# A two-layer decoder step on one core: the order of the first loads, and which half of an expert's second weight chunk is split ahead of the expert's results

### What does this kernel compute?

```python
def _mixer(x, pos, k_pos, past_k, past_v, conv_prev, h0, layer, w_in, ...):
    q, k, v, z, xbc, dt = jnp.split(x @ w_in, IN_SPLITS, axis=-1)
    q = _rope(q...); k = _rope(k...)
    ...
    dt = jax.nn.softplus(dt + dt_bias)
    a_head = -jnp.exp(a_log)
    ...

def _swiglu(x, w_gu, w_down):
    g, u = jnp.split(x @ w_gu, 2, axis=-1)
    return (jax.nn.silu(g) * u) @ w_down

def _moe(x, w_router, w_exp_gu, w_exp_down):
    logits = x @ w_router
    top_v, top_i = lax.top_k(logits, TOP_K)
    gates = jax.nn.softmax(top_v, axis=-1)
    gate = jnp.sum(jax.nn.one_hot(top_i, N_EXPERTS) * gates[..., None], axis=-2)
    out = jnp.zeros_like(x)
    for e in range(N_EXPERTS):
        out = out + _swiglu(x, w_exp_gu[e], w_exp_down[e]) * gate[..., e:e + 1]
    return out
```

### Which lines change?

At the start the identity is loaded first and alone, then x, then the columns of q. The other constants and the packed vectors come behind q, the memory rows behind k. The transposes of the vectors and of the memory rows move behind k's products, and two of x's transposed banks are taken by ScalarE instead of VectorE. The thin weights and small vectors are issued by GpSimd, and their waits are split: layer 0's `wdt` and the small vectors on one semaphore, layer 1's `wdt` and the router's weights on another. The products of `dt` stand behind the second tile of q, in both layers. In the expert loop the first half of the next expert's chunk 1 is split ahead of the results, together with chunk 0, and the four scatter pairs follow chunks 1 to 4 instead of 0 to 3. Left out of the diff below are the renamed waits and the placing of two tensors in the shared scratch space.

```diff
--- before.py
+++ after.py
@@ -199,8 +198,10 @@
...
                 add("V" if t == 2 else "A", "tok", c, t)
-                if c == "q" and t == DECODE_FIRST[0]:
+                if c == "q" and t == DECODE_FIRST[1]:
                     add("V", "dt")
+                if l == 0 and c == "k" and t == DECODE_FIRST[-1]:
+                    g += [(("vec",), "V")] + [(("mem", n), "A") for n in range(4)]
         add("V", "acs")
@@ -310,9 +311,12 @@
-    c = [(("x",), 2, "pe", ("xin", 4)), (("mem",), 1, "pe", ("mem", 3))]
+    c = [(("x",), 2, "pe", ("xin", 4))]
     for l in range(L):
-        c += [((l, n), 1, "pe", (l, "tok", n, DECODE_FIRST[-1])) for n in ("q", "k")]
+        c += [((l, "q"), 1, "pe", (l, "tok", "q", DECODE_FIRST[-1]))]
+        c += [((l, "k"), 1, "pe", (l, "tok", "k", DECODE_FIRST[-1]))]
+        if l == 0:
+            c += [(("mem",), 1, "pe", ("mem", 3))]
         c += [((l, "xbc0"), 1, "pe", (l, "xbc", 3)), ((l, "xbc1"), 1, "pe", (l, "xbc", 7))]
@@ -684,25 +689,32 @@
...
         def _(sp):
-            sp.dma_start(const[:], a["consts"]).then_inc(const_landed, 16)
-            for j, (src, r0) in enumerate((
-                    (a["ln_g"].rearrange("l i (k n) -> (l i k) n", n=P), 0),
-                    (a["ln_b"].rearrange("l i (k n) -> (l i k) n", n=P), 48),
-                    (a["ssm_norm_w"].rearrange("l (k n) -> (l k) n", n=P), 96),
-                    (a["attn_norm_w"], 104),
-                    (a["conv_b"].rearrange("l (k n) -> (l k) n", n=P), 106))):
-                sp.dma_start(vraw[r0:r0 + src.shape[0], 0, :], src).then_inc(vecs_landed, 16)
-            sp.dma_start(vraw[0:64, 1, :], a["conv_w"].rearrange("l i (k n) -> (l i k) n", n=P)
-                         ).then_inc(vecs_landed, 16)
+            sp.dma_start(const[:, C_ID:C_ID + P], a["consts"][:, C_ID:C_ID + P]).then_inc(ident_landed, 16)
             s = rg.claim(sp, ("x",))
...
                          ).then_inc(landed[s], 16)
-            s = rg.claim(sp, ("mem",))
-            sp.dma_start(ring[:, s, 0:2048].rearrange("p (t n) -> p t n", t=2),
-                         a["mem_prompt"].rearrange("o (t p) n -> p (o t) n", p=P)).then_inc(landed[s], 16)
-            sp.dma_start(ptab[:], a["page_table"].rearrange("b g -> (b g)").unsqueeze(0)).then_inc(ptab_landed, 16)
+            def first_vectors():
+                sp.dma_start(const[:, C_ID + P:NCONST], a["consts"][:, C_ID + P:NCONST]).then_inc(const_landed, 16)
+                for j, (src, r0) in enumerate((
+                        (a["ln_g"].rearrange("l i (k n) -> (l i k) n", n=P), 0),
+                        (a["ln_b"].rearrange("l i (k n) -> (l i k) n", n=P), 48),
+                        (a["ssm_norm_w"].rearrange("l (k n) -> (l k) n", n=P), 96),
+                        (a["attn_norm_w"], 104),
+                        (a["conv_b"].rearrange("l (k n) -> (l k) n", n=P), 106))):
+                    sp.dma_start(vraw[r0:r0 + src.shape[0], 0, :], src).then_inc(vecs_landed, 16)
+                sp.dma_start(vraw[0:64, 1, :], a["conv_w"].rearrange("l i (k n) -> (l i k) n", n=P)
+                             ).then_inc(vecs_landed, 16)
+            def memory_rows():
+                s = rg.claim(sp, ("mem",))
+                sp.dma_start(ring[:, s, 0:2048].rearrange("p (t n) -> p t n", t=2),
+                             a["mem_prompt"].rearrange("o (t p) n -> p (o t) n", p=P)).then_inc(landed[s], 16)
+                sp.dma_start(ptab[:], a["page_table"].rearrange("b g -> (b g)").unsqueeze(0)).then_inc(ptab_landed, 16)
@@ -724,17 +736,11 @@
...
                 if l == 0:
-                    for i, n in enumerate(("dt_bias", "a_log", "d_skip")):
-                        sp.dma_start(raw8[:, i], a[n].partition_broadcast(P)).then_inc(small_landed, 16)
-                    with nc.allow_non_contiguous_dma(reason="sixteen words"):
-                        for i, n in enumerate(("dt_bias", "a_log")):
-                            sp.dma_start(col8[:, i, :], a[n].rearrange("l h -> h l")).then_inc(small_landed, 16)
-                    sp.dma_start(lraw, a["lambda_params"].partition_broadcast(P)).then_inc(small_landed, 16)
-                    for n in range(L):
-                        sp.dma_start(wdt[:, n], a["w_in"][n, :, 3072:3080].rearrange("(k p) n -> p k n", p=P)
-                                     ).then_inc(small_landed, 16)
-                    sp.dma_start(wr[:], a["w_router"][0].rearrange("(k p) n -> p k n", p=P)).then_inc(small_landed, 16)
-                for key, c0 in (("k", 512), ("xbc0", 2048), ("xbc1", 2560)):
+                    first_vectors()
+                columns((l, "k"), w_in, 512)
+                if l == 0:
+                    memory_rows()
+                for key, c0 in (("xbc0", 2048), ("xbc1", 2560)):
                     columns((l, key), w_in, c0)
@@ -889,6 +895,17 @@
             G.memset(xpad[:, :, 0:3], 0.0).then_inc(buffers_set, 1)
+            def time_step_weights(n, landed_by):
+                pool.dma_start(wdt[:, n], a["w_in"][n, :, 3072:3080].rearrange("(k p) n -> p k n", p=P)
+                               ).then_inc(landed_by, 16)
+            time_step_weights(0, small_landed)
+            for i, n in enumerate(("dt_bias", "a_log", "d_skip")):
+                pool.dma_start(raw8[:, i], a[n].partition_broadcast(P)).then_inc(small_landed, 16)
+            with nc.allow_non_contiguous_dma(reason="sixteen words"):
+                for i, n in enumerate(("dt_bias", "a_log")):
+                    pool.dma_start(col8[:, i, :], a[n].rearrange("l h -> h l")).then_inc(small_landed, 16)
+            pool.dma_start(lraw, a["lambda_params"].partition_broadcast(P)).then_inc(small_landed, 16)
             pool.wait_ge(const_landed, 16)
@@ -918,6 +935,9 @@
...
+                if l == 0:
+                    time_step_weights(1, thin_landed)
+                    pool.dma_start(wr[:], a["w_router"][0].rearrange("(k p) n -> p k n", p=P)).then_inc(thin_landed, 16)
                 copied(pool, (l, "dtb"))
@@ -1174,8 +1194,8 @@
...
                     gate_up(f)
-                    if 2 * f < KT:
-                        scatter_before(f)
+                    if f and 2 * (f - 1) < KT:
+                        scatter_before(f - 1)
                     if f and f % 2 == 0:
@@ -1383,8 +1412,8 @@
...
                         token_major(c, t, first)
-                        if first:
-                            pe.wait_ge(small_landed, 16 * 9)
+                        if c == "q" and t == DECODE_FIRST[1]:
+                            pe.wait_ge(*((thin_landed, 16 * 2) if l else (small_landed, 16 * 7)))
                             bk = turns.open(pe, (l, "dt"))
@@ -1392,8 +1421,12 @@
...
                             full(last)
+                    if l == 0 and c == "k":
+                        vector_columns()
+                        memory_columns()
                 bk = turns.open(pe, (l, "acs"))
+                pe.wait_ge(const_landed, 16)
                 da_ready.wait(pe, l)
@@ -1772,11 +1805,13 @@
...
-            def high_part(e, c, p, after=None):
+            def high_part(e, c, p, halves=(0, 1), after=None):
...
                 for j, h in halves_of(p):
+                    if j not in halves:
+                        continue
                     if after is not None:
@@ -1803,7 +1838,7 @@
                 for p in range(1, NGU + NDN):
-                    high_part(e, c, p)
+                    high_part(e, c, p, (1,) if p == 1 else (0, 1))
                     if p <= NGU and p % 2:
@@ -1817,6 +1852,7 @@
...
                     high_part(e + 1, c, 0, after=e)
+                    high_part(e + 1, c, 1, (0,), after=e)
                 act.wait_ge(dn_done, i * NDN + NDN)
@@ -1893,10 +1930,10 @@
             S.preload_act_table_set(EXP_AND_LN)
-            for n in range(4):
-                copy_out(("mem", n), memT[:, 4 * (n % 2):4 * (n % 2) + 4, (n // 2) * P:(n // 2 + 1) * P],
+            for n in (1, 3):
+                copy_out(("xin", n), xT[:, 4:8, (n // 2) * P:(n // 2 + 1) * P],
                          lambda bk: bk[:].rearrange("p (k n) -> p k n", k=4))
-            act.wait_ge(small_landed, 16 * 9)
+            act.wait_ge(small_landed, 16 * 7)
             step.inc(S.activation(raw8[:, 1], raw8[:, 1], ACT.Exp))
@@ -1926,6 +1963,10 @@
...
                             copy_out((l, "tok", name, t), qk_raw[:, t, 512 * c:512 * (c + 1)], lambda bk: bk[:])
+                    if l == 0 and c == 1:
+                        for n in range(4):
+                            copy_out(("mem", n), memT[:, 4 * (n % 2):4 * (n % 2) + 4, (n // 2) * P:(n // 2 + 1) * P],
+                                     lambda bk: bk[:].rearrange("p (k n) -> p k n", k=4))
                 decays_in.wait(act, l)
@@ -2163,8 +2204,10 @@
...
-            def low_part(e, c, p):
+            def low_part(e, c, p, halves=(0, 1)):
                 for j, h in halves_of(p):
+                    if j not in halves:
```

(57 more changed lines are left out.)

### What did one profiled run look like?

How to read it: one execution, slowest core, us unless ns; L and a number is a source line. 1 busy time by engine, 2 the same in 40 slices (tenths; PEclk the granted TensorE clock), 3 DMA queues, 4 the chain that set the end, 5 groups by cost and what they waited for, 6 DMA issues and landing times.

```text
span 1790.7 us, 23663 instructions
## 1 busy us (share of the span) xinstructions
PE 1743.2 (97%) x8760; PEld 1362.3 (76%) x8760; DVE 1214.5 (68%) x1659; ACT 845.4 (47%) x898; POOL 111.8 (6%) x120
## 2 busy tenths in 40 slices
PE   7999999999999999999999999999999999999998
PEld 4646487689999574558677888888888888888886
DVE  2687635255544287552715989899898989898994
ACT  1122211144442122212204777777777777777774
POOL 0630000000000252000001000000000000000000
PEclk9999999999999999999998999999999999999999
DMA  9556554855424445663672989899998989898980
GB/s 321 189 201 213 217 188 153 287 171 188 166 94 178 156 162 199 218 229 135 242 258 72 349 298 381 335 380 338 372 394 315 392 318 387 320 384 336 379 321 26
DMA packets 218514, 459.32 MB, mean 257 GB/s; under 512 B 10878, under 2 KB 49976, under 8 KB 218422
## 3 DMA queue, kind: packets, MB, share of 16 engines
q1 hardware_dynamic: 212710, 442.63, 68.3%
q0 software_dynamic: 3424, 11.50, 2.0%
q10 hardware_dynamic: 2304, 4.20, 0.6%
HBM read 444.97 MB, written 13.46 MB: 256 GB/s over the span
## 4 chain that ended last, share of the span: by engine, by line
PE 85%; DVE 7%; ACT 4%; issue 1%; DMA 1%; SPq 1%; POOL 0%; ACTq 0%; DVEq 0%; POOLq 0%
PE bank L1228 83%; PE bank L1232 3%; DVE arena L2701 1%; DVE ring_low L2170 1%; ACT high L1784 1%; DMA out<-mem_rows 1%; DVE R L2315 1%; ACT L1784 1%; ACT arena L1855 0%; POOL arena L972 0%; ACT ye_high L1823 0%; ACT SQ L1876 0%; DVE st L2673 0%; DVE st L2594 0%; SPq L734 0%
## 5 line engine op out<-in xcount | busy, mean ns | idle before, releaser
L2170 DVE TENSOR_TENSOR ring_low<-ring,high 128x2048 fp32r<-128x2048 f32 x264 | 598.7, 2288 | 81.3 <-ACT high L1784 80.5
L1784 ACT ACTIVATE high<-ring 128x2048 fp32r<-128x2048 f32 x264 | 505.1, 1918 | 141.8 <-PE bank L1228 137.6
L1228 PE MATMUL bank<-high,xg_high 128*128 128x512 f32 x704 | 278.1, 395 | 7.3 <-DVE ring_low L2170 7.0
L1228 PE MATMUL bank<-ring_low,xg_high 128*128 128x512 f32 x704 | 274.6, 390 | 0.0
L1228 PE MATMUL bank<-high,xg_low 128*128 128x512 f32 x704 | 274.2, 389 | 0.0
L1228 PEld LDWEIGHTS bank<-high,xg_high 128*128 128x128 f32 x704 | 132.2, 188 | 34.7 <-DVE ring_low L2170 8.4
L1228 PEld LDWEIGHTS bank<-ring_low,xg_high 128*128 128x128 f32 x704 | 132.2, 188 | 28.0
L1228 PEld LDWEIGHTS bank<-high,xg_low 128*128 128x128 f32 x704 | 132.3, 188 | 25.7
L1855 ACT ACTIVATE arena<-bank 128x512 f32<-128x512 f32 (+3 forms) x95 | 46.3, 525 | 217.1 <-PE bank L1228 141.5
L1228 PE MATMUL bank<-high,he_high 128*128 128x512 f32 x352 | 140.0, 398 | 0.0
L1228 PE MATMUL bank<-ring_low,he_high 128*128 128x512 f32 x352 | 137.4, 390 | 0.0
(11 more groups left out here) (327 smaller groups left out, 2578.0 us busy)
## 6 DMA issues: line engine op xcount, KB each, us to landing
ring<-in_w_exp_gu SPq DMA_DIRECT2D x176, 1024.0 KB, 9.9
ring<-in_w_exp_down SPq DMA_DIRECT2D x40, 2048.0 KB, 10.5
ring<-in_w_in SPq DMA_DIRECT2D x12, 2048.0 KB, 11.2
ring<-in_w_ffn_gu SPq DMA_DIRECT2D x22, 1024.0 KB, 8.7
ring<-in_w_ckv SPq DMA_DIRECT2D x8, 2048.0 KB, 9.1
ring<-in_cache_mem_k SPq DMA_DIRECT2D x16, 1024.0 KB, 8.1
ring<-in_cache_mem_v SPq DMA_DIRECT2D x16, 1024.0 KB, 6.6
ring<-in_cache_attn_k SPq DMA_DIRECT2D x32, 256.0 KB, 3.9
```

Source lines behind the costliest of these rows:

```text
L1228: return M.matmul(out, lhsT, rhs, start=start, stop=stop)
L1784: S.activation(high_bufs[h % HIGH_BUFS][:], ring[:, s, j * HALF:(j + 1) * HALF], ACT.Copy).then_inc(split_high, 1)
L2170: V.tensor_tensor(ring_low[:, s, part], ring[:, s, part], high_bufs[h % HIGH_BUFS][:], ALU.subtract).then_inc(split_low, 1)
```

### What were the times without the change?

| what | value |
|---|---|
| median time | 1795.13 us |
| the profiled execution: its time | 1792.82 us |
| the profiled execution: its span | 1790.7 us |
| PE busy | 1743.2 us (97%) |
| DVE busy | 1214.5 us (68%) |
| ACT busy | 845.4 us (47%) |
| mean granted TensorE clock | 0.993 |
| PE idle before the expert matmuls `high,xg_high`, ended by DVE `ring_low` | 7.0 us |
| PE idle in the first 60 us until the last thin weights (`wr`) had landed | 0.9 us |
| mean DMA rate over the span | 257 GB/s |

### Did it help?

New time over old: 1.0104, so slower.

The changed kernel takes 1815.21 us, the median of 5 runs (1812.01 to 1816.26), against 1795.72 us before (1794.13 to 1797.69): a ratio of 1.0104, with a 95% interval of 1.0089 to 1.0119. The forecast was 1787.1. The profiled execution after has a span of 1813.0 us, 22.3 more than the 1790.7 before.

A forecast was written before the change was run, and what follows sets the result against it. The prediction followed TensorE: waiting for loads at the start, nearly gapless from q on, with 7 waits of about 1.0 us at changes of expert. Sum: 1795.1 - 5 (start) - 3 (experts) = 1787.1 us, range 1781.5 to 1791.5.

The forecast's parts named there:

- 5 us won at the start: Start: q's earlier landing 6.5 us, less 2.5 for moved transposes, plus 0.9 for a wait gone; about 5 us.
- 3 us in the expert loop: Changes of expert: 0.4 us won an expert, 3 us over 7; the full 7 us only if the new wait is hidden.
- ScalarE's work after the last down product: Change of expert: results 1.27 us, a table load and two high halves of 3.72 keep their length; only the order changes.
- the first low half: Second chunk of the next expert: ready near 1177.9 us, before TensorE needs it at 1178.9.
- The loop's gain of 0.4 us an expert: Change of expert: most of TensorE's 1.00 us wait becomes one of 0.7 us half a chunk later; 0.4 us counted.
- a wait of 0.62 us came half a chunk later (0.7 forecast): Second chunk's second low half: ready near 1182.3 us, wanted by TensorE at 1181.6, so a wait of 0.7 us.
- q was to land near 12 us: Start: q's columns land near 12 us by estimate, some 6.5 us before its first product's former start at 18.53.
- not near 6: Start: x is issued about 2.6 us sooner, so its transposes start near 6 us and end near 10.7.
- a delay by the small packets of GpSimd's loads: Start: small packets might delay q, lowering the start's gain from about 5 us to 3.
- the 0.9 us wait for the thin weights: Start: TensorE's 0.9 us wait for the thin weights goes, counted as gain.
- near the 2.5 forecast: Behind k: the memory and vector transposes, about 2.5 us at the full clock, run where TensorE has no gap.
- The strongest way to a slower end: GpSimd's thin loads land after about 30 us, hold the time-step products, later expert waits lengthen: about 1799 us; slower: 0.05.

### Why was the prediction wrong?

Forecast were 1787.1 us, from 5 us won at the start and 3 us in the expert loop; measured were 1815.21 against 1795.72.

**The main cause: the half that is split ahead waits for a signal that comes 12 matmuls too late.** The forecast let ScalarE's work after the last down product keep its length and change only its order, so that the first low half would be ready before TensorE needs it. That step failed. The order changed, and with it what the first piece waits for. The half goes into the buffer of the last down half, and the helper that guards this buffer waits for the 17th rise of a semaphore that an expert raises 16 times; the 17th comes with the first half of the next expert's first chunk. ScalarE idled 3.52 us there (0.80 before), started at 1181.71 where TensorE had begun the next expert at 1178.79, and passed those 2.7 us (12 matmuls of 0.227) on to the results, to the second high half, and to TensorE, which now stopped for 1.61, 1.36 and 0.17 us in each change of expert instead of once for 1.0. An expert took 101.03 us instead of 98.23, and there are 7 changes: 19.6 of the 22.3 us between the two profiled spans. With that one condition set right and nothing else touched, the expert took 98.39 us and the kernel 1800.83 us, against 1815.21: the wait is 18.5 of the 19.6 us. The prediction reckoned as if the wait were on the last down product; the helper had not been called for that half before.

**The loop's gain of 0.4 us an expert was wrong too, even with the right wait.** Its pieces were right once the condition was set right: the first half was in time, and a wait of 0.62 us came half a chunk later (0.7 forecast). The third chunk started 12.66 us behind the expert's first product (1189.84 less 1177.18), where before it was 13.13 (1186.60 less 1173.47). But by then the kernel before had two scatter pairs (products that put an expert's results back to token columns) behind it and this one had one. A pair takes 0.48 us, which is the whole difference, and the first used to fit into a wait. With the pairs moved alone an expert took 0.50 us more, with the split ahead alone 0.36 less (97.87), with both 98.39 against 98.23 before. The sum had left out the pair that moves from inside a wait to outside it, and a wait of 0.20 us at the third chunk.

**The start's 5 us did not come.** The kernel with the new start and the old loop took 1795.58 us, ratio 1.0005 (0.9990 to 1.0021). The first term below was mis-sized, the second was left out, and the third held:
- q was to land near 12 us. Its first product started at 16.46 us in the changed kernel (x's transposes began at 7.30, not near 6, but that held nothing up). The forecast had allowed 2 us for a delay by the small packets of GpSimd's loads; these loads cost 3.4. With constants and k held back the product started at 15.85, with GpSimd's seven loads held too at 12.44, each in one run. The Trainium skill, page "DMA: Bandwidth & Descriptors", section "Why a DMA increments its semaphore by 16 and not by 1", says that up to 16 engines finish independently and each adds its own count, so a load has landed when the last is through; the tail of 76 and 8 GB/s ahead of 15.85 us agrees.
- What the stop ahead of q costs behind it was left out. TensorE idled 4.83 us there (0.59 before), and q's first products, those of the sample tokens, took 3.64 us, against 2.23 behind the memory rows' transposes and 1.92 in the kernel where q came early, behind a stop of 0.92 us. The work from q to k's end grew from 39.05 to 40.01 us although the 0.9 us wait for the thin weights had gone. In this trace the granted clock was 0.50 from 15 us, the lower of its two levels (1.2 GHz). That the clock is the cause is likely but not shown: with only the condition of the wait set right, the profile's rows read 1.00 from 12 to 18 us, and the same products, started at 17.02, took 3.64 us too.
- The transposes moved behind k cost 2.2 us (56.31 to 58.51), near the 2.5 forecast.

Together: 2.07 us won at q's first product (16.46 against 18.53), 0.96 and 2.2 lost, 1.1 us behind at the first product after the transposes. The rest of the 2.8 us in the changed kernel's trace is one more wait of TensorE, 1.97 us (0.29 before), for an operand of VectorE's that came late because GpSimd held VectorE up. That differs from run to run: in seven traces with the new start the wait was 0.81 to 1.97 us in five and nothing in two.

How much of the few microseconds between the other medians is the start's stays open. With the condition set right the kernel took 5.2 us more than before, of which the loop explains 1.1; with only the scatter pairs moved it took 4.8 more, of which the loop explains 3.5. Both have the new start, whose ten runs alone spread from 1792.72 to 1804.88.

The strongest way to a slower end was named as the thin loads landing after 30 us. Those that the time-step products of layer 0 need landed by 13.6 us, and no product waited for them. What they delayed, with the other small loads of GpSimd, was q.

### What carries over to other kernels?

When work is put ahead of a point where buffers are handed over, read what its wait resolves to for the new index: a counter that skips one case makes it wait for the next iteration, without error and without deadlock. A piece of work that stands inside a wait is free; count it in full when it is moved out. Small loads on another queue can delay a large one that is in flight, here by 3.4 us. Holding them back moves the wait to whatever needs them: here TensorE then stopped 2.13 us for the thin weights, and at 63.7 us the kernel was as far as without the hold.

### What did the runs show of the hardware?

- VectorE can be held until a GpSimd instruction ends, and who is first decides: a copy of 8x8 elements from SBUF to SBUF took 0.15 us where GpSimd started at most 0.01 us ahead (two traces), and 1.22 to 1.26 us where it was 0.02 to 0.07 us ahead (five traces). In the kernel before it began in the middle of a GpSimd instruction, took 0.73 us and ended at 59.52, that instruction at 59.50. The Trainium skill, page "SBUF — State Buffer", section "Who interferes with whom", calls the port pair that the two engines share an exclusive lock: a VectorE instruction in a 2-port mode, which a copy can enter, and a GpSimd instruction contend for it, and the second to issue fully blocks. The trace of the changed kernel agrees, the copy ended at 61.14 and GpSimd's instruction at 61.12.
- GpSimd's seven small loads (0.32 MB in the first 20 us, 256 KB of it one broadcast vector, and 32 KB of thin weights in runs of 32 bytes) took the transfer rate from 385 to 132 GB/s at 8 us with the engines fully busy, and put q's first product back by 3.4 us. Which of the seven does it is not shown.
- A stop of TensorE costs more than the idle time it is charged with: behind it the first matmul takes 0.34 us to the next one's start instead of 0.227 (1186.00 to 1186.34 in the changed kernel). Two short stops, 0.62 and 0.20 us, cost no less than one of 1.00: from an expert's first product to its third chunk the time beside matmuls and scatter pairs was the same 1.3 us.
- One kernel's time varied by several microseconds: before 1792.73 to 1798.60 in 25 runs, the start alone 1792.72 to 1804.88 in 10, the longest of these at a mean granted clock of 0.986, the shortest at 0.992. A difference of 1 us in the loop is read from its period in the trace, not from such medians.
